# Order of work inside a step of the joint attention stream: VectorE scales first, TensorE makes page scores first

**Profile.** The page is one execution under the profiler, slowest core; times in us unless marked ns, Lnnn a source line. Parts: engine busy times, 40 slices in busy tenths (PEclk is TensorE's granted clock), DMA queues, the critical chain, the costliest instruction groups (busy, mean ns, idle before and its releaser), DMA issues. The chain is left out here.

```text
span 2591.5 us, 41142 instructions
## 1 busy us (share of the span) xinstructions
PE 2311.3 (89%) x15977; PEld 2092.9 (81%) x15977; DVE 1090.8 (42%) x2461; ACT 695.3 (27%) x1391; POOL 416.3 (16%) x374
## 2 busy tenths in 40 slices
PE   8999675876888887999899969899999999999995
PEld 7799664774555556999798956699999999999995
DVE  2212355125566573122217203427755555553335
ACT  3210153103555563011135002435211111121122
POOL 0000011320322211212111100011212212222220
PEclk9999887788999998999899989999999999999997
DMA  3211203877433423111131043512111111111212
GB/s 135 96 48 49 15 1 104 282 255 273 165 133 104 134 84 104 49 49 42 62 107 33 17 146 131 199 49 96 46 49 49 41 49 49 38 40 49 108 41 75
DMA packets 114348, 233.22 MB, mean 90 GB/s; under 512 B 23442, under 2 KB 76339, under 8 KB 110723
## 3 DMA queue, kind: packets, MB, share of 16 engines
q1 hardware_dynamic: 85034, 177.94, 20.9%
q0 software_dynamic: 10368, 28.33, 3.3%
q10 hardware_dynamic: 18754, 24.35, 2.7%
HBM read 207.28 MB, written 27.47 MB: 91 GB/s over the span
## 5 line engine op out<-in xcount | busy, mean ns | idle before, releaser
L88 PE MATMUL psum<-x_half_high,ff_half 128*128 128x352 f32 x3240 | 792.2, 324 | 13.9 <-DVE h_again_low L69 9.0
L88 PEld LDWEIGHTS psum<-x_half_high,ff_half 128*128 128x128 f32 x3240 | 568.6, 189 | 15.2 <-DVE ff_half L69 9.2
L88 PE MATMUL psum<-h_again_low,ff_half 128*128 128x352 f32 x1176 | 379.0, 322 | 0.0
L69 POOL TENSOR_TENSOR ff_half<-ring,ff_half 128x1024 fp32r<-128x1024 f32 (+2 forms) x85 | 177.2, 2086 | 760.9 <-ACT ff_half L3048 760.9
L88 PEld LDWEIGHTS psum<-h_again_low,ff_half 128*128 128x128 f32 x1176 | 222.8, 189 | 0.0
L88 PE MATMUL psum<-merged_high,oq_half 128*128 128x352 f32 x768 | 190.0, 328 | 13.0 <-DVE oq_half L69 12.8
L3048 ACT ACTIVATE ff_half<-ring 128x1024 fp32r<-128x1024 f32 (+2 forms) x88 | 78.0, 888 | 433.5 <-PE psum L88 407.3
L88 PE MATMUL psum<-mid_low,ff_half 128*128 128x352 f32 x516 | 167.0, 324 | 0.0
L88 PEld LDWEIGHTS psum<-merged_high,oq_half 128*128 128x128 f32 x768 | 136.4, 192 | 13.5 <-DVE oq_half L69 13.1
L1706 PE MATMUL psum<-consts,na_p 128*128 128x128 f32 x528 | 86.5, 303 | 50.5 <-DVE na_p L1987 41.2
L1706 PEld LDWEIGHTS psum<-consts,na_p 128*128 128x128 f32 x528 | 62.0, 152 | 83.5 <-DVE na_p L1987 58.9
(11 more groups left out here) (551 smaller groups left out, 4232.6 us busy)
## 6 DMA issues: line engine op xcount, KB each, us to landing
na_kv<-in_pool SPq DMA_DIRECT2D x128, 128.0 KB, 3.5
na_kv<-in_pool POOLq DMA_DIRECT2D x128, 128.0 KB, 4.0
sab_kv<-in_pool SPq DMA_DIRECT2D x96, 128.0 KB, 4.4
mg_w<-in_w_merge SPq DMA_DIRECT2D x16, 768.0 KB, 4.4
sab_kv<-in_pool POOLq DMA_DIRECT2D x88, 128.0 KB, 4.7
ring<-in_f_wu SPq DMA_DIRECT2D x22, 512.0 KB, 3.7
ring<-in_f_wg SPq DMA_DIRECT2D x22, 512.0 KB, 3.7
sab_kv<-in_pool ACTq DMA_DIRECT2D x72, 128.0 KB, 4.6
```

The source lines that it names most:

```text
L69: return engine.tensor_tensor(low, x, high.bitcast(F32), ALU.subtract)
L88: ins = nc.tensor.matmul(out, w[a], x[b], start=first and n == 0, stop=last and n == 2)
```

**Old kernel.**

| | us |
|---|---|
| median of 3 runs | 2598.74 |
| lowest, highest | 2597.78, 2602.55 |
| the profiled execution's time | 2593.48 |
| the profiled execution's span | 2591.5 |

**Task.**

```python
# for each branch: compressed blocks, selected blocks, sliding window of 512
s = einsum('btghd,bcgd->bghtc', qg, k).astype(float32) * scale + bias
p = masked_softmax(s, mask)                 # softmax over the keys, then masked
o = einsum('bghtc,bcgd->btghd', p, v)
# the three branches are combined with learned gates
g = sigmoid(gates)
o = g[..., 0] * o_cmp + g[..., 1] * o_sel + g[..., 2] * o_win
```

**Modification.** Two loops that give the order within a step are changed. VectorE's step was store (n-1), logits (n+3), scaling (n+2), or store, scaling, logits where item n+3 is a page chunk; it becomes scaling (n+2), store (n-1), logits (n+3) for every item. TensorE's step was scores (n+3), turn (n+1), values (n), with the scores last where item n+3 is a page chunk; it becomes scores, turn, values for every item. ScalarE's order and all waits on semaphores stay.

```diff
             for n in range(-3, U):
-                paged = n + 3 < U and items[n + 3][0] == PAGES
-                if n + 3 < U and not paged:
+                if n + 3 < U:
                     scores(n + 3)
                 if 0 <= n + 1 < U:
                     turn(n + 1)
                 if n >= 0:
                     values(n)
-                if paged:
-                    scores(n + 3)
...
             for n in range(-3, U + 1):
+                if 0 <= n + 2 < U:
+                    factors(n + 2)
                 if n >= 1:
                     store(n - 1)
-                paged = n + 3 < U and items[n + 3][0] == PAGES
-                if n + 3 < U and not paged:
-                    logits(n + 3)
-                if 0 <= n + 2 < U:
-                    factors(n + 2)
-                if paged:
+                if n + 3 < U:
                     logits(n + 3)
```

**Estimate beforehand.** VectorE's serial loop was taken to bound the sparse-attention stream: 235 busy + 109 exposed + 4 + 15 = 363 us, plus 33 of waits = 396, 18 more than before; kernel 2617 us, range 2594 to 2645.

**After the run.** The kernel now needs 0.68% more time.

| | before | after |
|---|---|---|
| median us | 2597.78 (7 runs) | 2616.48 (7 runs) |
| lowest, highest us | 2593.19, 2603.69 | 2609.86, 2622.05 |
| span of the profiled execution us | 2591.5 | 2614.3 |
| mean granted TensorE clock | 0.942 | 0.943 |

The ratio after to before is 1.0068, 95% interval 1.005 to 1.0086: 0.7% slower, 18.7 us between the medians.

A forecast was written before the change was run, and what follows sets the result against it.

The forecast's parts named there:

- Step 1: Sparse-attention stream, VectorE: logits, exponential, scaling and next logits become one serial loop, exposing 1.7 us for each of 64 items, 109 us.
- Step 2: Sparse-attention stream: VectorE's loop comes to 363 us, plus 33 us of waits makes 396 us, 18 more than before.
- 33 for waits that don't overlap: Sparse-attention stream: heavy page chunks and wide tiles bind different engines, so 33 us of waits were added to 363 us.
- Step 3: TensorE's order in the stream: earlier page scores shorten waits, but inside the 396 us, with no size of their own.
- Step 4: VectorE's loop: nothing but a late store can fill the gap before the scaling; no size given.
- nothing is added: Sparse-attention stream: no work is added or removed, only the order changes; VectorE's busy time taken as 235 us.
- The way to the other side: TensorE and VectorE's loop overlap nearly fully, 41.2 and 34.9 us waits vanish: stream about 365 us, kernel 2586; faster 0.13.

**Why the prediction was right, and what its sum left unpriced.**

The change let VectorE scale an item directly behind making its logits, and it put TensorE's scores of page chunks ahead of turns and values. The forecast was 2617 us (2594 to 2645), slower by 18 us; measured were 2616.48 us against 2597.78, ratio 1.0068 (1.005 to 1.0086).

**The main cause** is the exposed exponential. VectorE scales item n+2 right behind the logits of n+2, while ScalarE's exponential of that item has only just become possible. In the changed kernel all 64 scalings wait for it, 105.2 us in total, where the kernel before had 4.3 us. With the scaling taken one item later (n+1 instead of n+2), so that another item's logits lie between again, and all else as in the change, those waits were gone and the kernel took 2570.94 us: 45.5 us less than with the change. That is also 1.1% less than the kernel before (0.9892, 0.9869 to 0.9915), and this gain isn't the scaling's: between tile items VectorE's order was then that of the kernel before, and the gain came with TensorE's half of the change.

**Step 1, the serial loop and its price: right.** The forecast was that logits, exponential, scaling and the next logits form one serial loop, at 1.7 us for each of 64 items, 109 us. Measured were 1.64 us each, 105.2 us. The pieces add up on the timeline of one item: two exponentials of 512 columns run one behind the other in 0.72 and 0.70 us, and the accumulator's read adds 0.09 us behind the second: 1.51 us, and 0.04 us of handover on either side, 1.59 us. The Trainium skill, page "ScalarE: Activation LUTs", section "What ACT_TABLE_LOAD costs", gives an activation with a bias pointer as about 280 ns + 0.833 ns a column; worked out from that, an estimate is 707 ns at 512 columns and 387 ns at 128. The trace of the kernel before has 717 and 389 ns for them, and agrees. One clause of this step was wrong: that a late store could fill the gap. In the changed kernel the store comes behind the scaling, when the wait is over, and fills nothing; all 64 scalings waited.

**Step 2, from the loop to the length of the stream: right in sum.** The forecast was 235 us of VectorE's busy time + 109 exposed + 4 for the compressed branch's exponentials + 15 of idle start + 33 for waits that don't overlap = 396 us. From us 602 to the start of the last turn it took 396.6 us (998.6 - 602): 239.0 busy, 105.2 exposed and 52.4 of everything else, where 52 were forecast. The 33 us in it were a judgement, and that they fit so well is partly luck: with VectorE's new order alone, on TensorE's old one, the stream took 425.9 us and the same remainder is 81.0 us (425.9 - 240.9 - 104.0). So was the total: the change was to cost 18 us and cost 18.7 between the medians, with a judgement of 33 us inside.

**Why 101 us more of one wait cost only 18 us.** VectorE was waiting already: 107.4 us for scores (61.1 for tiles, 46.3 for page chunks). With the change it comes to the scores later and finds them ready; 14.1 us of these waits are left. So VectorE's account is +100.9 us for exponentials, -93.3 for scores, +3.9 busy, and the rest, 6.7 us, in small rows (first scores of a pass, strips, gaps): 18.2 us in all. The kernel before hid the exponential by doing other work; the changed one hides TensorE's work behind the exponential.

**Step 3, the page scores: the right sign, and no price.** The forecast said that earlier page scores shorten waits, but are inside the estimate, since TensorE no longer sets the pace. That step failed in size: they are a large term. With VectorE's new order in both kernels, TensorE's new order alone took 29.8 us from the time (2646.3 to 2616.48). TensorE's half of the change alone (page scores ahead of turn and values) made the kernel 1.0% faster (2573.32 us, ratio 0.99, 0.9877 to 0.9924); the waits for page scores fell from 46.3 us to none. VectorE's half alone (scaling of n+2 ahead of the logits of n+3) made it 1.9% slower (2646.3 us, ratio 1.0189, 1.0165 to 1.0213). The net of 0.7% is a difference of two effects, each larger than it. They don't quite add (-1.0 and +1.9 give +0.9): page scores ahead of the turn also keep clear of TensorE's waits for ScalarE's copies, 49.9 us with VectorE's half alone and 19.3 us with both. This reason is read from the waits and not tested by itself. TensorE's mean granted clock over the stream differs between these kernels too: 0.94 before and with both halves, 0.89 with VectorE's half alone (busy 337.3 us), 0.96 with TensorE's half alone (busy 313.5 us). A part of what each half costs or gains may come through TensorE's clock, and no run separates it. For the whole change no such part is to be seen, since its clock is that of the kernel before.

**Step 4, the store: a side effect.** With the store put back ahead of the scaling the waits for exponentials fell to 91.4 us and the kernel took 2608.74 us, about 8 us less than with the change and still 0.5% slower than before (1.0048, 1.003 to 1.0065).

**What the forecast got wrong in small:** it said that nothing is added. VectorE's busy time rose by 3.9 us: three pairs of its scalings came to run beside work of GpSimd and took up to 2.73 us instead of 1.14 us.

**The way to the other side**, nearly full overlap of TensorE with VectorE's loop and the stream at 365 us, didn't happen: it took 396.6 us. Faster streams, 358.4 us with TensorE's half alone and 355.5 us with the scaling one item later, came only without the exposed exponential, so they are not this way.

**What to carry to other kernels.**

In a software pipeline, check for each engine how many of its own instructions lie between the one that hands work to another engine and the one that takes it back. If they are neighbours, the other engine's latency is paid in full each time, here 1.64 us in 64 items; one item's distance brought it to nothing and gave 45.5 us. Count along the sequence that repeats, and not from the head of a step: moving an instruction from the end of one step to the head of the next, for the same item, changes nothing. A change of two orders is two changes: run each alone, since here 1.0% of gain was hidden under 1.9% of loss.

**What the runs showed of the hardware that was not expected.**

The scaling of 640 columns got dearer: 706 ns on the mean after, 610 before, by shape in the stream (busy us and mean ns behind the bar). In the two other kernels that scale item n+2 ahead of the logits of n+3 it was 707 and 721 ns. Before, then after:

```profile
L1987 DVE TENSOR_SCALAR na_p<-na_p,na_rs,branch_gates 128x640 f32<-128x640 f32 x40 | 22.7, 610 | 0.7
```

```profile
L1983 DVE TENSOR_SCALAR na_p<-na_p,na_rs,branch_gates 128x640 f32<-128x640 f32 x40 | 26.6, 706 | 0.7
```

It is three pairs that make the difference, 26.6 - 22.7 = 3.9 us. One of them on the timeline after:

```profile
767.92 1.05 POOL L1577 COPY na_wstrip<-na_strip 128x1024 f32<-128x1024 f32 x1
767.98 0.17 DVE L1979 RECIPROCAL na_rs<-na_sums 128x2 f32<-128x2 f32 x1 [1.80 <-ACT na_p L1808]
768.18 2.26 DVE L1983 TENSOR_SCALAR na_p<-na_p,na_rs,branch_gates 128x640 f32<-128x640 f32 x2
768.92 0.64 POOL L1578 TENSOR_TENSOR na_wstrip<-na_strip,consts 128x256 f32<-128x256 f32 x1
```

Two scalings that took 1.14 us together elsewhere (at 736.64 us of the kernel before) took 2.26 us here, beside GpSimd's two operations, which end at 769.56; the scaling ends 0.88 us behind them. The other two pairs, at 673.33 and 868.63 us, took 2.73 and 2.26 us beside the same two operations and also ended 0.88 us behind them. The first of the two:

```profile
673.33 2.73 DVE L1983 TENSOR_SCALAR na_p<-na_p,na_rs,branch_gates 128x640 f32<-128x640 f32 x2
673.53 1.05 POOL L1577 COPY na_wstrip<-na_strip 128x1024 f32<-128x1024 f32 x1
```

In the kernel before, GpSimd's two operations ran once beside logits, which read PSUM and kept their 0.69 us (at 668.74 and 669.77 us), and twice while VectorE was idle (from 757.93 and 857.04 us). The Trainium skill, page "SBUF — State Buffer", section "SBUF: two separate sides", says that VectorE in some modes and GpSimd share one pair of ports as an exclusive lock, so that the one that comes second is blocked for the whole of the other's instruction; the trace fits that for two of the pairs, where GpSimd's copy started first. In the third the scaling's record starts 0.20 us ahead of the copy's (673.33 and 673.53 us) and the scaling was still the one held up, which the starts in the profile don't explain. No run here moved GpSimd's work away to test it. With the scaling one item later the 640-column scalings were back at 611 ns.
